# The start of a channel mixer: order of loads, PSUM bank pairs and one carry addition

## The diff under test

In `out_sp` the loads of x are issued in another order between the transposes. In `ffn_sp` the load of `norm_ffn_post` with its waits moves behind the fifth and sixth loads of up-weights, and the first load of down-weights goes to f = 3. `uset` turns the three bank pairs, so that the first group takes the pair whose last output block is earliest: on odd cores banks 4 and 5 (block 10) in place of 0 and 1 (block 12), on even cores banks 0 and 1 (block 16) as before. In `ffn_pool` the first carry of a tile (`fix`) goes ahead of the last addition to x1 of the tile before.

```diff
@@ out_sp
-        for n in range(NEXT + 3):
-            if 5 <= n < NEXT and n % 2:
-                load_xr(n)
-            if 5 <= n <= 8:
-                transpose_x1(e, n - 5)
+        load_xr(5)
+        load_xr(7)
+        for eb in range(4):
+            transpose_x1(e, eb)
+            if eb in (0, 2):
+                load_xr(9 + eb)
+        for eb in range(13, NEXT, 2):
+            load_xr(eb)
@@
+    FIRST_SET = min(range(3), key=lambda i: max(eb for eb in range(NEXT) if out_bank(eb) == 2 * i))
 
     def uset(g):
-        return ((0, 1), (2, 3), (4, 5))[g % 3]
+        return ((0, 1), (2, 3), (4, 5))[(g + FIRST_SET) % 3]
@@ ffn_pool
             for w in range(1, NFC + 2):
-                if w - 1 < NFC and ti:
-                    fix(w - 1)
+                if w - 1 < NFC and ti and w > 1:
+                    fix(ti, w - 1)
                 if 0 <= w - 2:
                     product(w - 2)
...
                 to_rstd(e, 66 + eb, dms_dve.at(eb), drstd_pool, eb)
+                if eb == bl[-1]:
+                    fix(ti + 1, 0)
                 e.wait_ge(*dtm_dve.at(eb))
                 e.tensor_tensor(out=x1.ap[:, eb, :], in0=x1.ap[:, eb, :], in1=tmpe.ap, op=ALU.add).then_inc(*dx_pool.inc(eb))
@@ ffn_sp
         e.wait_ge(*op_pe.at(NEXT - 1))
         load_up(e, NW - 1)
-        e.wait_ge(*x1_pool.at(NEXT - 1))
-        e.wait_ge(*x1_dve.at(NEXT - 1))
-        e.wait_ge(*xsq_act.at(NEXT - 1))
-        e.dma_start(out=wfpost_bc.ap, in_=vec["norm_ffn_post"].partition_broadcast(P)).then_inc(*bc_ld[2].inc(0))
-        for i in range(4):
-            e.wait_ge(*dscr_st[i].at(8 + i if i < 3 else 7))
+
+        def load_wfpost():
+            e.wait_ge(*x1_pool.at(NEXT - 1))
+            e.wait_ge(*x1_dve.at(NEXT - 1))
+            e.wait_ge(*xsq_act.at(NEXT - 1))
+            e.dma_start(out=wfpost_bc.ap, in_=vec["norm_ffn_post"].partition_broadcast(P)).then_inc(*bc_ld[2].inc(0))
+            for i in range(4):
+                e.wait_ge(*dscr_st[i].at(8 + i if i < 3 else 7))
+
@@
                 load_up(e, NFC * ti + f + NW)
                 if ti and f == 0:
                     store(blocks_of(ti - 1)[-1])
-                if jobs < 5 and f % 2:
+                if ti == 0 and f == 1:
+                    load_wfpost()
+                if jobs < 5 and f % 2 and f > 1:
```

More of the change, by code:

```diff
@@ L2210, in ffn_pool, with fix @@
     def ffn_pool(e):
+        def fix(ti, f):
+            g = NFC * ti + f
+            yb = yag[g % 3]
+            hv = hA.ap.rearrange("p (a f) c -> p a f c", a=2)[:, :, f, :]
+            if f == 0:
+                e.wait_ge(*hal_dve.at(ti))
+            e.wait_ge(*(halo_act.at(g) if ti == LAST else yb_act.at((g, 1))))
+            e.tensor_tensor(out=yb.ap[:, :, 0:2], in0=yb.ap[:, :, 0:2], in1=hv, op=ALU.add).then_inc(*fix_pool.inc(g))
         for ti, (eb0, n, lo) in enumerate(TL):
             g0, last, hi, b0 = NFC * ti, ti == LAST, n * P, (P if lo else 0)
[L2214 to L2220, removed]
             def product(f):
```

## The program it belongs to

```python
def causal_dwconv(u, w, b):          # width 3, left-padded
    S = u.shape[1]
    up = jnp.pad(u, ((0, 0), (CONV_W - 1, 0), (0, 0)))
    y = b
    for j in range(CONV_W):
        y = y + w[j] * up[:, j:j + S]
    return y
...
        x = x + rmsnorm(merged @ w_out[l], norm_mix_post[l])
        h = rmsnorm(x, norm_ffn_pre[l])
        u = causal_dwconv(h @ w_up[l], conv_w[l], conv_b[l])           # (B,S,2*D_FF)
        a, g = jnp.split(u, 2, axis=-1)
        x = x + rmsnorm((jax.nn.gelu(g) * a) @ w_down[l], norm_ffn_post[l])
```

## Baseline

| what | value |
| --- | --- |
| time, median of three | 1573.65 us |
| profiled execution: its time, its span | 1572.8 us, 1571.2 us |
| spans of the even cores 0, 2, 4, 6 | 1567.9, 1569.7, 1569.2, 1570.5 us |
| spans of the odd cores 1, 3, 5, 7 | 1570.2, 1571.2, 1569.4, 1570.0 us |
| TensorE busy, core 3 | 1513.2 us, 96% of the span |
| granted TensorE clock, core 3, 1190 to 1220 us; 1220 to 1400 us | 0.94; 1.00 of full speed |
| DMA, core 3, 1190 to 1220 us; 1240 to 1260 us | 327; 152 GB/s |
| TensorE idle until the convolution at a tile's start, core 3 | 2.7 us in 2 waits |

### Profiler output for the unedited kernel

The page is one execution under the profiler, slowest core; times in us unless marked ns, Lnnn a source line. Parts: engine busy times, 40 slices in busy tenths (PEclk is TensorE's granted clock), DMA queues, the critical chain, the costliest instruction groups (busy, mean ns, idle before and its releaser), DMA issues.

```text
span 1571.2 us, 35111 instructions; the slowest of 8 cores (1567.9 to 1571.2 us)
## 1 busy us (share of the span) xinstructions
PE 1513.2 (96%) x12084; PEld 931.9 (59%) x12084; DVE 682.4 (43%) x1386; ACT 976.0 (62%) x1919; POOL 368.3 (23%) x495
## 2 busy tenths in 40 slices
PE   4889999999999999999999999999998999999998
PEld 2445555557777777777777765555544544455463
DVE  4666445452222222222222222322277858649493
ACT  4675557566888888888888884222266536436262
POOL 1010002010101111111111013323274334334343
PEclk9999999999999999999999999999998999999999
DMA  9652005001515362525232316222176644346361
GB/s 293 211 184 71 18 18 68 21 22 24 68 34 67 52 92 51 74 49 61 48 54 49 83 29 151 86 89 108 57 224 242 235 120 155 104 144 202 112 191 41
DMA packets 106150, 157.21 MB, mean 100 GB/s; under 512 B 73328, under 2 KB 75632, under 8 KB 102384
## 3 DMA queue, kind: packets, MB, share of 16 engines
q1 hardware_dynamic: 75616, 129.07, 26.8%
q0 software_dynamic: 30208, 25.69, 11.6%
q10 hardware_dynamic: 144, 0.10, 0.0%
HBM read 159.04 MB, written 27.79 MB: 119 GB/s over the span
## 4 chain that ended last, share of the span: by engine, by line
PE 86%; ACT 4%; issue 3%; DVE 3%; DMA 2%; POOL 1%; SPq 0%; DVEq 0%; ACTq 0%; POOLq 0%
PE psum L2036 15%; PE psum L1726 11%; PE psum L473 10%; PE psum L1483 10%; PE psum L1459 10%; PE psum L1445 9%; PE psum L2056 8%; PE psum L1439 7%; PE psum L503 3%; ACT arena L1562 2%; DMA arena<-x 1%; PE psum L1831 1%; PE psum L438 1%; PE psum L573 1%; DVE arena L1020 1%
## 5 line engine op out<-in xcount | busy, mean ns | idle before, releaser
L1562 ACT ACTIVATE arena<-psum,arena 128x384 bf16<-128x384 f32 (+4 forms) x872 | 506.3, 593 | 85.8 <-PE psum L1459 54.6
L1483 PE MATMUL psum<-arena 128*128 128x129 bf16 x2856 | 304.8, 220 | 0.3 <-POOL arena L1659 0.2
L1459 PE MATMUL psum<-arena 128*128 128x384 bf16 (+4 forms) x872 | 288.5, 331 | 3.8 <-ACT arena L1562 3.2
L1570 DVE CAST arena<-psum 128x512 bf16<-128x512 f32 (+3 forms) x170 | 106.0, 624 | 409.0 <-PE psum L1445 251.8
L1483 PEld LDWEIGHTS psum<-arena 128*128 128x128 bf16 x2856 | 218.8, 98 | 86.3 <-issue 0.9
L2036 PE MATMUL psum<-arena 128*128 128x384 bf16 (+2 forms) x1408 | 253.8, 344 | 8.7 <-DVE arena L1890 3.5
L1445 PE MATMUL psum<-arena 128*128 128x512 bf16 (+3 forms) x832 | 238.6, 350 | 0.0
L2151 DVE SCALAR_TENSOR_TENSOR arena<-psum,arena 128x383 f32<-128x383 f32 (+2 forms) x352 | 219.0, 646 | 43.0 <-POOL arena L2220 15.3
L2036 PEld LDWEIGHTS psum<-arena 128*128 128x128 bf16 x1408 | 138.9, 99 | 123.5 <-issue 15.6
L473 PE MATMUL psum<-arena 128*128 128x512 bf16 x880 | 204.4, 383 | 3.6 <-ACT arena L712 2.0
L1726 PE MATMUL psum<-arena 128*128 128x416 bf16 (+1 forms) x984 | 174.4, 340 | 0.5 <-POOL arena L1623 0.5
(11 more groups left out here) (149 smaller groups left out, 1416.9 us busy)
## 6 DMA issues: line engine op xcount, KB each, us to landing
arena<-wup_scr SPq DMA_DIRECT2D x88, 512.0 KB, 4.2
arena<-x SPq DMA_DIRECT2D x34, 512.0 KB, 4.3
arena<-w_merge SPq DMA_DIRECT2D x32, 512.0 KB, 5.7
arena<-w_mem SPq DMA_DIRECT2D x12, 1024.0 KB, 8.8
wup_scr<-w_up POOLq DMA_DIRECT2D x11, 1024.0 KB, 9.1
arena<-w_fox POOLq DMA_DIRECT2D x24, 256.0 KB, 10.0
arena<-x SPq DMA_DIRECT2D x6, 1024.0 KB, 8.3
out<-arena SPq DMA_DIRECT2D x12, 512.0 KB, 2.8
```

What stands on the lines that cost most here:

```text
L1459: e.matmul(bank(lgb)[:, 0:a.hi - a.c0], lhsT=kT[s_].ap[:, a.j * P:(a.j + 1) * P], rhs=qT[s_].ap[:, eb0 * P + a.c0:eb0 * P + a.hi], start=T ...
L1483: ins = e.matmul(bank(acc[i // 2])[:, (i % 2) * 129:(i % 2) * 129 + 129], lhsT=pt.ap[:, i * P:(i + 1) * P], rhs=vx[s_].ap[:, a.j, :], star ...
L1562: e.activation(out=pT[n % 6].ap[:, a.c0:a.hi], in_=bank(LG[n % 2])[:, 0:a.hi - a.c0], func=AF.Exp, scale=QSCALE, bias=bias_c.ap[:, n % NSH ...
L1570: e.tensor_copy(out=o_, in_=i_).then_inc(*prj_dve.inc(pc.m))
```

## Forecast, written ahead of the run

TensorE was taken to bound the part from output projection to span end; on even cores 2.2 + 1.8 + 1.4 = 5.4 us goes, leaving core 6 at about 1565.1. Time falls 6.1 us to 1567.6 us, range 1565.0 to 1571.3.

## Timing with the edit

About level: a run takes 0.32% less time than it did.

| what | before | after |
| --- | --- | --- |
| time, median of seven runs each | 1573.91 us | 1567.71 us |
| ratio to the kernel before, 95% interval | | 0.9968 (0.9958 to 0.9979) |
| profiled execution: its time, its span | 1572.8, 1571.2 us | 1566.41, 1564.8 us |
| spans of the even cores 0, 2, 4, 6 in it | 1567.9, 1569.7, 1569.2, 1570.5 us | 1562.5, 1564.1, 1562.1, 1561.7 us |
| spans of the odd cores 1, 3, 5, 7 in it | 1570.2, 1571.2, 1569.4, 1570.0 us | 1564.8, 1563.2, 1561.2, 1563.1 us |

The kernel is faster by 0.3%. Over the seven executions after, the even cores' spans have a mean of 1564.2 us and the odd ones' of 1562.0 us.

A forecast was written before the change was run, and what follows sets the result against it.

The forecast's parts named there:

- An even core gets back 2.2 us of wait and 1.8 us of slow clock: At the fifth up-weight load on even cores: issued some 5 us earlier, it closes TensorE's 2.2 us hole; 1.8 us of pace returns.
- The carry ahead of the last addition closes a hole of 1.4 us on the path: Before the last, narrower tile on even cores: convolution no longer waits behind carry and GpSimd addition, so 1.4 us goes.
- The odd cores fall by 9 to 11 us and stop being the slowest: Odd cores: most of 3.5 us for the 13th block, 2.5 us of load, 2.7 us at tile ends, slow pace go.
- Slower, if the moved loads collide with the down-weights: DMA engines, weight loads moved forward: a new 4 us wait and slow clock eat the gain, 1575 us; slower given 0.04.

## Afterwards

### Why the prediction was right, and where it was not

**The main cause.** The kernel became faster because the up-weights of the fifth group no longer stand behind the norm weight's load, and so behind the last squared x1, in SyncE's stream. With this one part made alone on the kernel before, the median time fell from 1573.2 to 1568.58 us, a ratio of 0.9972 (0.9962 to 0.9981), against 0.9963 (0.9950 to 0.9976) for the whole change on the same chip. With this one part undone and the three others kept, the ratio was 0.9989 (0.9976 to 1.0003). On the profile it is the load of 6.86 us that ended TensorE's hole of 2.2 us on an even core, gone after. That part also moved the first down-weights two groups back, and before the change these had gone out 0.85 us behind the fifth up-weights. How much of the gain their delay brings by itself was not run; the load goes out 5.4 us earlier in its tile, which covers the hole of 2.2 us without it.

**An even core gets back 2.2 us of wait and 1.8 us of slow clock: right.** Together 4.0 us were forecast, read on core 6. From the output projection's last matmul to the end, the even cores took 556.6 us in the mean before and 552.7 us with the norm weight alone moved: 3.9 us. On core 4 it was less: it waited 1.9 us before, its clock stayed at 1.00, and its first tile was 2.0 us longer than after the change, against 4.1 to 4.6 us on the other three. The slow clock was real: 64.01 us for 288 matmuls before, and 75.97 us for all 352 of the tile after. With the norm weight put back, core 4 ran at a granted clock of 0.66 in the 5 us behind its hole. The Trainium skill (TensorE: Matmul & The Clock Gate, Part 1: The HAM clock gate) has a clock of only two levels, 1.2 and 2.4 GHz, that falls when the engine idles; by that rule 0.66 is a mean over both levels, and the pace of 17 matmuls against 24 in 5 us agrees. The size of the wait is less fixed than the forecast took it to be: with the norm weight put back it was 1.3, 1.5, 2.9 and 3.0 us on the four even cores.

**The carry ahead of the last addition closes a hole of 1.4 us on the path: this step failed as a term of the time.** The hole did go, though it stood after the third group of the narrow tile (one of three blocks) and not before the tile, as the prediction had it. With the carry behind, TensorE waits 1.28 to 1.40 us there in every narrow tile that follows another, in all 36 such places of three kernels (before, norm weight alone, carry put back); with the carry ahead, in none of 60 (five kernels). But in 24 of these 60 another hole stands after the fifth group, 0.17 to 3.05 us long, 0.55 us in the mean over all 60 (32.9 us in all), and ten of them are of 1.9 us or more. It is not in any of the 36.

The cause is the lead of the sixth group's weights. Their load waits in SyncE's stream for the store of the last block, and the store for the addition that now comes after the carry. That made it 0.55 us later (7.30 us after the tile's first matmul in place of 6.75), and with its own hole closed TensorE arrives 1.4 us sooner: the load has 5.9 us where it had 7.8, and on core 1 it took 7.87. The prediction looked at the engines and left out both SyncE's stream and the load that TensorE comes to next. Six of the ten long holes stand on cores whose clock was otherwise full, and five of these cost 1.8 us more than themselves: after 2.27 us on core 0 the clock was 0.58 for 4 us, while 1.39 us with the carry behind left it at 1.00. A certain 1.4 us was traded for a rare 2 to 4 us, and the time is that of the slowest of eight cores. So the mean span of the even cores fell by 0.9 us against the norm weight alone, and their slowest stayed at 1566.5 us. In the profiled executions of those two kernels even this small gain is absent: from the output projection's last matmul to the end the even cores took 553.1 us with the whole change and 552.7 us with the norm weight alone. Without the store ahead of it the load could go out when the second group is through, by estimate 5.3 us into the tile (two thirds of the 7.96 us that three groups take), and would have some 7.9 us. That is read from the traces; a kernel with the store behind that load was not run.

**The odd cores fall by 9 to 11 us and stop being the slowest: direction right, size too large.** Their mean span fell by 8.5 us over the executions of one chip (1569.7 to 1561.2) and by 7.1 us between the first profiled executions before and after (1570.2 to 1563.1). The wait for the 13th normalised block went from 3.0 or 3.5 us to 0.4 us by the turned pairs; with the pairs turned back it was 3.0 us on all four. What was left out are the new holes of the last paragraph, up to 2.4 us on an odd core of the changed kernel, and small waits in the first tile: 0.4 and 0.3 us for the convolution, which TensorE now follows closely, and one of up to 1.2 us later on. Core 1, with 3.2 us of waits for up-weights, was the slowest in one execution of seven. The turned pairs bought nothing that can be measured in the time: with them turned back the ratio was 0.9970 (0.9958 to 0.9983), as the odd cores then only came level with the even ones (mean spans 1566.6 and 1567.0 us). The new order of the x loads wasn't run by itself; VectorE's wait for x in the output projection, 0.5 to 2.3 us on the odd cores before, is gone after.

**Slower, if the moved loads collide with the down-weights: small.** The DMA engines did go near 400 GB/s in the first tile, as before. TensorE waited 0.65 and 0.23 us there on core 1, 1.17 and 0.25 us on core 3, and not at all on the even cores; the clock stayed at 1.00.

**The number.** 1567.6 us were forecast and 1567.71 us measured, with 6.1 us of fall against 6.2. By the ratio, 0.9968 (0.9958 to 0.9979), the fall is 5.0 us (3.3 to 6.6). That the number came so close is luck in part, for two errors nearly cancel. The slowest span was forecast at 1565.1 us and has a median of 1566.2 us, as the carry's 1.4 us came through only in part. Against that, the sum put the time 2.5 us above the slowest span, as it took the time from a median (1573.65) and the span from one profiled execution (1571.2); within one execution the time lies 1.5 to 1.6 us above the slowest span, before as after (1572.8 and 1571.2, 1566.41 and 1564.8).

### What to carry to other kernels

A hole of the busiest engine is to be followed to the issue of the load that ends it, and from there to what stood before that load in the issuing engine's stream: here one norm weight with an early wait cost about four microseconds. When a hole is closed, the engine comes sooner to all that follows; and when an instruction is put ahead of another, the stores and loads that wait behind the one pushed back go out later. Take both off the time that each load has, and compare what is left with the longest landing in the trace, not with its median. Where the slowest of many cores is timed, a short hole on every core can be cheaper than a longer one on some, most of all if the longer one also lowers the clock.

### What the runs showed of the hardware

The same 512 KB load of up-weights at the same place of the program landed 4.2 to 8.6 us after its issue over 60 places in five kernels, where the median of this kind over the whole kernel before is 4.2 us; this spread, not the mean, made the new holes. Why the longest of them, 7.5 us and more in ten places, never came up in the 36 places with the earlier issue stays open.

Holes of 1.28 to 1.40 us showed no lower clock in the windows looked at (1.00 on cores 0, 3 and 6). Between 2 and 2.4 us the length did not decide it. A narrow tile without a hole takes TensorE 57.36 us. With holes of 2.07, 2.12, 2.20, 2.27 and 2.36 us it took 1.8 us more than the hole, with 15 matmuls in 4 us where 27 had gone behind the one of 2.27 us (a granted clock of 0.58, mostly at 1.2 GHz). With holes of 1.99 and 2.21 us, on core 3 of two kernels, it took only 0.2 us more, at 1.00.

The Trainium skill (DMA: Bandwidth & Descriptors, Anatomy of one DMA) says that a wait on a semaphore is spent on the issuing sequencer before the DMA is dispatched; the traces agree, with the up-weights going out 0.68 us after the norm weight (1022.16 and 1022.85 us on core 6 before) though their buffer had been free for some 5 us.
